# Decoder layer on eight cores: which up weights are converted ahead, and when the second pass's x is loaded

## What was changed

Of the eleven up units, numbers 19, 21, 23, 25 and 27 are still converted ahead, at the second pass's units HI, HI+1, GA, GA+1 and HG. Units 18, 20, 22, 24, 26 and 28 are loaded with a cast in the second pass and stored back. The load of the second pass's x is issued at the step `str`, and no longer at the first pass's unit O.

```diff
-CAST = {(0, u) for u in range(U_UP)} | {(1, u) for u in range(U_DN, NU_W)}
-CONVERTED = list(range(U_UP, U_DN))
+CONVERTED = [U_UP + n for n in (1, 3, 5, 7, 9)]
+CAST = {(0, u) for u in range(U_UP)} | {(1, u) for u in range(U_UP, NU_W) if u not in CONVERTED}
 CONVERT = dict(zip([(st, s) for st, s in ORDER if s[0] == "unit" and (
-    (st == 0 and s[1] >= U_O) or (st == 1 and s[1] < U_UP and s[1] not in (U_F, U_F + 1, U_KV)) or (st == 2 and s[1] == U_KD))], CONVERTED))
+    st == 1 and s[1] in (U_HI, U_HI + 1, U_GA, U_GA + 1, U_HG))], CONVERTED))
...
-                    if st == 0 and s[1] == U_O:
-                        pool.wait_ge(*G["tr_s"].at())
-                        load_x(1)
...
                         if u != CONVERTED[0]:
-                            pool.wait_ge(*G["wc"].at(u - 1))
+                            pool.wait_ge(*G["wc"].at(CONVERTED[CONVERTED.index(u) - 1]))
                         pool.dma_start(out=Wb_d[u], in_=W_d[u]).then_inc(*G["wc"].dma(u))
...
+                elif kind == "str":
+                    pool.wait_ge(*G["tr_s"].at())
+                    load_x(1)
```

## The program it belongs to

```python
def conv_ffn(x, conv_buf, w_up_l, conv_w_l, conv_b_l, w_down_l):
    u, val = jnp.split(x @ w_up_l, 2, axis=-1)
    u_ext = jnp.concatenate([conv_buf, u], axis=1)
    c = conv_b_l + sum(conv_w_l[j] * u_ext[:, j:j + T] for j in range(CONV_W))
    h = jax.nn.gelu(c) * val
    return h @ w_down_l, u_ext[:, -(CONV_W - 1):]
...
    x = layer_norm(DEEPNORM_ALPHA * x + merged @ w_out_l, ln1_g_l, ln1_b_l)
    ffn_out, conv_state = conv_ffn(x, ...)
    x = layer_norm(DEEPNORM_ALPHA * x + ffn_out, ln2_g_l, ln2_b_l)
```

## Baseline

| What | Value |
| --- | --- |
| median of 3 timed runs | 1634.73 us (1633.45 to 1769.1) |
| profiled execution | 1632.86 us |
| span of the profiled core (core 7) | 1631.8 us |
| spans of all cores | 1607.9 to 1631.8 us |
| TensorE matmul busy | 1326.9 us (81%) |
| VectorE busy | 965.4 us (59%) |
| ScalarE busy | 742.9 us (46%) |
| GpSimd busy | 185.1 us (11%) |
| chain that ended last, share of DMA | 20%, of it `Wb<-W` 6% |
| `sb_wbuf<-W` (load with cast) | 24, median 14.4 us to landing |
| `Wb<-W` (conversion) | 11, median 13.7 us to landing |
| `sb_wbuf<-Wb` (bf16 load) | 134, median 5.4 us to landing |

### One profiled run, no edit

The page is one execution under the profiler, slowest core; times in us unless marked ns, Lnnn a source line. Parts: engine busy times, 40 slices in busy tenths (PEclk is TensorE's granted clock), DMA queues, the critical chain, the costliest instruction groups (busy, mean ns, idle before and its releaser), DMA issues.

```text
span 1631.8 us, 27414 instructions; the slowest of 8 cores (1607.9 to 1631.8 us)
## 1 busy us (share of the span) xinstructions
PE 1326.9 (81%) x8636; PEld 652.3 (40%) x8636; DVE 965.4 (59%) x1941; ACT 742.9 (46%) x1334; POOL 185.1 (11%) x255
## 2 busy tenths in 40 slices
PE   3465673467788899999988999999899999976994
PEld 2242342223344355544443444444344444432441
DVE  1431346525546658667777476777657577766744
ACT  1343332234565366543753554476355446724520
POOL 1111110002102000022020001202000021210001
PEclk9887775678898999999999999999999999987997
DMA  9999969987984433487443344593444443341441
GB/s 162 204 199 216 214 138 251 226 194 165 154 173 148 158 116 130 119 216 214 148 139 132 142 155 150 151 233 109 153 160 150 148 157 126 104 156 55 155 157 76
DMA packets 65437, 259.21 MB, mean 159 GB/s; under 512 B 8226, under 2 KB 29858, under 8 KB 41586
## 3 DMA queue, kind: packets, MB, share of 16 engines
q1 hardware_dynamic: 52482, 211.36, 39.0%
q0 software_dynamic: 12816, 46.11, 19.1%
HBM read 258.57 MB, written 60.45 MB: 195 GB/s over the span
## 4 chain that ended last, share of the span: by engine, by line
PE 54%; DMA 20%; DVE 12%; issue 7%; ACT 4%; POOL 1%; DVEq 0%; ACTq 0%; SPq 0%; POOLq 0%
PE pb L548 30%; PE pb L555 11%; PE pb L871 7%; DMA Wb<-W 6%; DMA sb_wbuf<-W 3%; DMA ss_xmT<-xmT 2%; DMA sb_wbuf<-Wb 2%; DVE sb_stat L1131 2%; DMA ss_kTc<-s 2%; DMA metakv<-sb_kv 1%; DMA sb_xTb<-cwv 1%; DVE sb_S L1260 1%; DVE sp_gt L1189 1%; PE pb L565 1%; DMA Wb<-sb_wbuf 1%
## 5 line engine op out<-in xcount | busy, mean ns | idle before, releaser
L548 PE MATMUL pb<-sp_ke,sb_wbuf 128*128 128x512 bf16 x1408 | 314.5, 382 | 2.7 <-ACT sp_ke L1076 1.5
L548 PEld LDWEIGHTS pb<-sp_ke,sb_wbuf 128*128 128x128 bf16 x1408 | 136.5, 98 | 161.1 <-issue 7.5
L555 PE MATMUL pb<-sb_wbuf,sb_xTb 128*128 128x512 bf16 x576 | 139.7, 390 | 9.9 <-ACT sb_v_st L959 4.6
L555 PE MATMUL pb<-sb_wbuf,sp_xTb 128*128 128x512 bf16 x576 | 139.3, 390 | 8.0 <-DMA sb_wbuf<-Wb 8.0
L548 PE MATMUL pb<-sb_xTb,sb_wbuf 128*128 128x512 bf16 x448 | 109.5, 403 | 19.2 <-DMA sb_xTb<-xT 7.4
L979 ACT ACTIVATE sb_tg<-pb 128x512 f32<-128x512 f32 x108 | 64.2, 595 | 122.4 <-PE pb L555 100.5
L1093 ACT ACTIVATE sp_rg<-pb 128x512 f32<-128x512 f32 x88 | 52.6, 598 | 128.2 <-PE pb L548 128.2
L548 PE MATMUL pb<-sp_xTb,sb_wbuf 128*128 128x512 bf16 x448 | 101.6, 379 | 7.2 <-ACT sb_v_st L959 4.1
L1227 DVE TENSOR_TENSOR sb_xe<-sb_xe,sb_masks 128x512 bf16<-128x512 bf16 x136 | 68.7, 523 | 59.7 <-ACT sb_xe L1008 57.2
L871 PE MATMUL pb<-sb_wbuf,sb_xe 128*128 128x512 bf16 x448 | 98.3, 379 | 0.0
L548 PE MATMUL pb<-ss_xTw,sb_wbuf 128*128 128x256 bf16 (+1 forms) x288 | 45.0, 322 | 53.1 <-DMA sb_wbuf<-W 36.5
(11 more groups left out here) (261 smaller groups left out, 2204.7 us busy)
## 6 DMA issues: line engine op xcount, KB each, us to landing
sb_wbuf<-Wb SPq DMA_DIRECT2D x134, 1024.0 KB, 5.4
sb_wbuf<-W POOLq DMA_DIRECT2D x24, 1024.0 KB, 14.4
Wb<-sb_wbuf SPq DMA_DIRECT2D x24, 1024.0 KB, 13.5
Wb<-W POOLq DMA_DIRECT2D x11, 1024.0 KB, 13.7
sb_xe<-xtok SPq DMA_DIRECT2D x34, 256.0 KB, 5.6
y<-sp_x SPq DMA_DIRECT2D x16, 512.0 KB, 3.0
ss_s0f<-s SPq DMA_DIRECT2D x8, 512.0 KB, 5.9
ss_kTc<-s SPq DMA_DIRECT2D x8, 512.0 KB, 5.5
```

The source lines that it names most:

```text
L548: ins = pe.matmul(pb[b][:, 0:n], lhsT=w[:, k, c4 * 128:(c4 + 1) * 128], rhs=rhs(k), start=(k == 0), stop=(k == 7))
L555: ins = pe.matmul(pb[b][0:m, :], lhsT=lhs(k), rhs=w[:, k, :], start=(k == 0), stop=(k == 7))
```

## Forecast, written ahead of the run

Where the change acts, transfers were taken to bind, not TensorE. The terms 20 + 6 - 3 gave about 23 us, plus a few from a higher clock: 25 us, so 1610 us, range 1592 to 1628.

## On the chip

The kernel needs nearly the same time, 0.49% less.

In 18 executions each on the same chip, the median went from 1639.72 to 1628.34 us. The ratio of the changed kernel to the kernel before is 0.9951, with a 95% interval of 0.9935 to 0.9967: faster by half a per cent, about 8 us, where 25 us were forecast; the 1628.34 us lie just above the forecast range, which ended at 1628. The medians are over every execution and the ratios over undisturbed ones only, so a ratio is not exactly the quotient of two medians. The profiled execution took 1628.2 us, its slowest core (core 2) 1627.0 us; the cores' spans lie between 1606.6 and 1627.0 us.

What follows compares the result with a forecast made beforehand.

Steps and rivals of the forecast that it cites:

- At the front, x and a weight load lose about 20 us: Second pass's front: the 29.62 us weight load lands in 8 to 10; with the wait for x, about 20 us back.
- Five conversions keep pace with the five units they ride on and free the gates, 6 us won: Second pass's gates: conversions of about 11 us keep pace, freeing most of ScalarE's 8.2 us wait, another 6 us.
- Loading x in the sample's state steps may cost 3 us: Sample's state steps: loading the second pass's x there may cost 3 us.
- Six casting loads in the up units stay hidden: Second pass's up units: at DMA share 0.32, some 10 us a unit, loads asked two units ahead should stay hidden.
- A few microseconds from a higher clock: No place named: a higher clock adds a few us, taking the sum from about 23 to 25 us.

## Afterwards

### Why the prediction was right and wrong

The main cause of the measured outcome: the change clears the front of the second pass (from the end of the sample's state steps to GpSimd's first cast) by 10.6 us on the mean of the cores, and 5.4 of them are lost again 60 us later, between GpSimd's last cast and the first gate product. There the load of the third pass's x and the four conversions behind it in GpSimd's queue need longer than TensorE takes to the gates. When only that load of x was issued later, the kernel took 0.9873 of the time before instead of 0.9951, the mean of ScalarE's longest wait for the gate product fell from 13.6 to 3.5 us, and the gate product came 51.1 instead of 62.3 us after GpSimd's last cast.

- *At the front, x and a weight load lose about 20 us.* Right in kind, too large by nearly half: 10.6 us on the mean of the cores (60.4 to 49.9, before rounding), 14.0 on core 7 (64.5 to 50.5), the core whose trace was read. The term took the 29.62 us of a load from issue to landing as if TensorE stood all of it. On that core TensorE worked on the first weight unit meanwhile, and its waits for transfers were 7.4 us for x and 3.4 us for weights. Another 2.8 us came from 16 matmuls that took 6.39 us at a granted clock of 0.56 and 3.62 us at 1.00 in the changed kernel. And the share of x was put too high: with the six casting loads alone, x at its old place, 10.0 us of the 10.6 are there; with x alone moved, 4.2. One core's trace misled here: on cores 0, 2, 5 and 6 TensorE waited for x 1.9 us at most, and the crowd held it by way of token rows, for which VectorE waited 8.0 to 11.7 us.
- *Five conversions keep pace with the five units they ride on and free the gates, 6 us won.* This is the step that failed, with the wrong sign: the mean of the longest wait for the gate product rose from 9.4 to 13.6 us. The conversion of 11.00 us that the sum used was one that ran with no x beside it; the median of the eleven was 13.7 us. The first of the five now goes out 1 us behind the load of the third pass's x and took 24.84 us on the slowest core; the four that must land before the gates took 24.84 + 12.63 + 12.33 + 12.33 = 62.1 us there. On the mean of the cores GpSimd got from the first issue to the fifth in 59.6 us, and in 49.5 us when that x was issued later. With no conversions at all the pass needs 48.3 us from GpSimd's last cast to the gate. So four conversions alone nearly keep pace and four with x do not, and half of the time won in front was waited away. The schedule adds to it: one conversion more than before, the one at unit HG, has its issue ahead of the gate product, so that four and not three must land behind x. No run moves that one alone, so its part stays open.
- *The wait itself or the traffic.* The forecast spoke only of the wait in GpSimd's program. With that wait removed and all transfers kept, the gates were free (3.2 us) but the time was 0.9974 of that before: a weight load of 38.52 us, at a DMA share of 1.04, held TensorE instead, 12.8 us. So the traffic had to leave the stretch, and not only the wait. With x issued just ahead of the gate (51.1 us to the gate), or with the conversions gone (48.3 us), it left and the stretch got shorter.
- *Loading x in the sample's state steps may cost 3 us.* From the sample's last gate product to the end of the state steps the mean went from 71.7 to 72.5 us: 0.9 before rounding, within what these means differ by between runs (71.0 to 72.6).
- *Six casting loads in the up units stay hidden.* Right. The stretch of 109.29 us is the same, TensorE is busy 50.00 of 50 us at a DMA share of 0.69, and from the gate to the end the mean is 1138.5 us against 1139.3. The margin is not large: with eleven casting loads the share was 0.97, TensorE was busy 113.49 of 120 us, and the stretch from the gate to the end grew by 7.2 us.
- *A few microseconds from a higher clock.* Won in front and lost at the gates. On the mean of the cores the granted clock rose from 0.75 to 0.80 between 300 and 350 us. Between 450 and 500 us, where TensorE waited for the gates, it fell from 0.92 to 0.85. Over the whole span it was 0.914 before and 0.915 after.

The gain came out at a third of the forecast because the gain in front was booked too high, by 9.4 us, and a loss at the gates was booked as a gain, 11.4 us apart: 10.6 + 1.7 - 5.4 + 0.8 is 7.7 us, where the sum of the forecast had 25. That 1628.34 us lies 0.3 us above the range and not inside it is chance: the kernel before itself had medians of 1634.73 us when the forecast was made and 1639.72 us beside the result.

### What to carry to other kernels

When work is taken off the front of a stretch, look for the next place where the same chain has to be met, here a product that stands behind transfers in an in-order program, and work out when that place is released after the change: what arrives earlier may only wait there longer, as here for 13.6 us instead of 9.4. Count the bytes that must pass before that point, with all loads of the queue among them, and not only the transfers that the change names. A load's time from issue to landing is not a wait; only the idle time of the engine that uses it may be booked, here 3.4 us of 29.62. And read more than one core: the transfer that bound core 7 was not the one that bound core 2.

### What was not expected of the hardware

When GpSimd no longer waited for each conversion, x and the conversions were under way together, and a load on SyncE's queue, 5.4 us on the median, then took 38.52 us: another issuing queue gave no protection. The Trainium skill, in "DMA: Bandwidth & Descriptors", section "Issuing engines are not separate DMA queues", says that DMAs issued from different engines share the same 16 DMA engines; this trace agrees, with 38.52 us for that load at a DMA share of 1.04. And the two parts of the change, the move of x and the casting loads, worth 0.42 and 0.48% alone, were worth 0.49% together.
